# Tail of a mixture-of-experts layer: the two gated rows of a token summed by TensorE through diagonal gate matrices instead of by VectorE

## The diff under test

The gates of every tile are turned into two 128 x 128 diagonal matrices by ScalarE (a copy of the identity scaled by the gate of each row), 16 in all, after the last block. For each tile TensorE multiplies the two gathered row buffers by their diagonals and accumulates both in PSUM, two banks of 512 columns, with two pairs of banks in turn. VectorE adds each bank to alpha x. A gather now waits for TensorE's products of the tile four before it, and ScalarE's throw-away output goes always to one PSUM buffer.

```diff
--- before.py
+++ after.py
@@ -178,7 +178,7 @@
             da_sq da_ms da_done lam_prod lam_exp rw_fill rw_evac rw_copied
             op_done op_sum ln_stat ln_norm ln_gain x1_ready x1_st x1_t x1_tev x1_half x1_half_t x1_half_tev gates_done rl_done rl_ev route_exp route_sel cnt_done
             slot_hot slot_sum up_done exp_g gate_step gated h_t h_tev down_done y_ev xg_t xg_tev
-            y_zero x1_scaled fin_sum fin_stat fin_norm fin_ready out_st gb_in ids_ready vchain achain pchain""".split()
+            y_zero x1_scaled fin_diag fin_rows fin_sum fin_stat fin_norm fin_ready out_st gb_in ids_ready vchain achain pchain""".split()
         S = {n: sem(n) for n in names}
         x_in = [sem(f"x_in{i}") for i in range(4)]
         w_arr = [sem(f"w_arr{i}") for i in range(4)]
@@ -531,6 +531,12 @@
         def sum_bufs(i):
             return mixT[:, 2 * (i % 4), :], mixT[:, 2 * (i % 4) + 1, :]
 
+        diag = region(8192, 2 * NT, P)
+
+        def row_bank(i, c):
+
+            return bank[4 + 2 * (i % 2) + c]
+
         def fin_stat(i):
 
             return [stat[:, 48 + 4 * (i % 4) + k:49 + 4 * (i % 4) + k] for k in range(4)]
@@ -720,7 +726,7 @@
 
             def token_rows(i):
                 if i >= 4:
-                    pool.wait_ge(S["fin_sum"], i - 3)
+                    pool.wait_ge(S["fin_rows"], i - 3)
                 for s in range(2):
                     pool.indirect_dma_start(sum_bufs(i)[s], None, y_d[:, :],
                                             bass.IndirectOffsetOnAxis(ap=slots[:, s, i:i + 1], axis=0)).then_inc(yg_in[i % 4], 16)
@@ -970,9 +976,16 @@
                 links[0] += 1
                 act.wait_ge(S["achain"], links[0])
 
+            for b in range(NE - 1, BLOCKS):
+                with when_used(act, used, b) if b >= NE else nullcontext():
+                    act.wait_ge(S["down_done"], b + 1)
+            for i in range(NT):
+                for s in range(2):
+                    last = A(diag[:, 2 * i + s, :], C(IDENT), ACT.Copy, scale=gates[:, s, i:i + 1])
+                last.then_inc(S["fin_diag"], 1)
             for i in range(NT):
                 mean, var, minus, rstd = fin_stat(i)
-                junk = pz[i % 2][:, :]
+                junk = pz[1][:, :]
                 if i >= 4:
                     act.wait_ge(S["fin_ready"], i - 3)
                 if i < NT - 1:
@@ -1462,12 +1475,10 @@
 
 
             def add_rows(i):
-                v.wait_ge(yg_in[i % 4], 32 * (i // 4 + 1))
-                s = x1[:, i, :]
-                for n, y in enumerate(sum_bufs(i)):
-                    last = STT(s, y, gates[:, n, i:i + 1], s, ALU.mult, ALU.add)
-                    if n == 0:
-                        link(last)
+                v.wait_ge(S["fin_rows"], i + 1)
+                for c in range(2):
+                    part = x1[:, i, c * 512:(c + 1) * 512]
+                    last = TT(part, part, row_bank(i, c), ALU.add)
                 last.then_inc(S["fin_sum"], 1)
 
             def finish(i):
@@ -1868,6 +1879,19 @@
                     with when_used(pe, used, b + 2) if b + 2 >= NE else nullcontext():
                         up(b + 2)
 
+            def sum_rows(i):
+                pe.wait_ge(S["fin_diag"], i + 1)
+                pe.wait_ge(yg_in[i % 4], 32 * (i // 4 + 1))
+                if i >= 2:
+                    pe.wait_ge(S["fin_sum"], i - 1)
+                for c in range(2):
+                    for n, y in enumerate(sum_bufs(i)):
+                        last = MM(row_bank(i, c), diag[:, 2 * i + n, :], y[:, c * 512:(c + 1) * 512], start=n == 0, stop=n == 1)
+                last.then_inc(S["fin_rows"], 1)
+
+            for i in range(NT):
+                sum_rows(i)
+
 
 # ---- launch ----
 _INS = ['x', 'w_in', 'w_out', 'da_lambda', 'da_subln', 'sc_conv', 'rw_mu', 'rw_vecs', 'rw_w_up', 'rw_a_up', 'rw_g_up',
```

## What the kernel has to compute

```python
x = layer_norm(ALPHA * x + mixed, ln_gain[l, 0], ln_bias[l, 0])
gate = take_along_axis(affinity, idx, axis=1)      # two experts per token
gate = gate / gate.sum(-1, keepdims=True)
ffn = sum over the two chosen experts e of gate_e * expert_e(x)
x = layer_norm(ALPHA * x + ffn, ln_gain[l, 1], ln_bias[l, 1])
```

## The kernel as it stood

| | us |
|---|---|
| median of 3 runs | 1200.99 |
| lowest and highest | 1198.8, 1201.61 |
| the profiled execution, its time | 1198.38 |
| the profiled execution, its span | 1196.6 |

### Profiler output for the unedited kernel

One profiled execution on the slowest core, in us unless ns is written; L12 is line 12 of the kernel. 1 busy time (PEld: TensorE's weight loads), 2 busy tenths in 40 slices (PEclk: granted clock), 3 DMA queues, 4 the chain that ended last, 5 costly groups with the idle time before them and its releaser, 6 DMA issues.

```text
span 1196.6 us, 18772 instructions
## 1 busy us (share of the span) xinstructions
PE 1084.0 (91%) x7806; PEld 604.4 (51%) x7806; DVE 585.9 (49%) x1022; ACT 382.0 (32%) x741; POOL 91.1 (8%) x82
## 2 busy tenths in 40 slices
PE   7999999999999988988899999999899999998800
PEld 4444434444445877767776554456655444443300
DVE  2130567470000867677599787752443232232258
ACT  0001120220002564674547555542102222211134
POOL 0011000100000101010010010010010000000050
PEclk9999999999999999998999999999789999998955
DMA  8281101000100000000003600014568999999574
GB/s 252 88 325 35 53 18 36 18 0 18 47 24 1 4 2 3 3 2 2 2 3 121 233 36 18 19 58 207 194 232 314 337 355 331 358 354 341 206 258 183
DMA packets 54439, 152.22 MB, mean 127 GB/s; under 512 B 8107, under 2 KB 32972, under 8 KB 47692
## 3 DMA queue, kind: packets, MB, share of 16 engines
q1 hardware_dynamic: 49164, 132.05, 30.4%
q0 software_dynamic: 5184, 18.88, 4.4%
HBM read 123.91 MB, written 27.00 MB: 126 GB/s over the span
## 4 chain that ended last, share of the span: by engine, by line
PE 80%; DVE 11%; DMA 4%; ACT 2%; issue 1%; SPq 1%; POOL 0%; ACTq 0%; POOLq 0%; DVEq 0%
PE pb L1524 24%; PE pb L1824 11%; PE pb L1740 9%; PE pb L1606 9%; PE pz L1848 6%; PE pb L1519 5%; PE pb L1494 3%; PE pb L1708 3%; PE pz L1679 3%; DVE arena L1168 2%; PE pz L1663 1%; DVE arena L1468 1%; PE pz L1780 1%; DMA mid<-in_moe_w_in 1%; PE pz L1747 1%
## 5 line engine op out<-in xcount | busy, mean ns | idle before, releaser
L1524 PE MATMUL pb<-arena 128*128 128x512 f32 x672 | 290.3, 593 | 2.3 <-DVE arena L1011 2.3
L1524 PEld LDWEIGHTS pb<-arena 128*128 128x128 f32 x672 | 127.1, 190 | 161.4 <-issue 159.9
L1740 PE MATMUL pb<-mid,mixT 128*128 128x512 f32 x256 | 118.5, 597 | 0.5 <-DMA mid<-in_w_out 0.5
L1606 PE MATMUL pb<-arena 64*64 64x64 f32 x2944 | 109.4, 225 | 9.5 <-DVE arena L1126 4.9
L1606 PEld LDWEIGHTS pb<-arena 64*64 64x64 f32 x2944 | 97.7, 138 | 24.4 <-DVE arena L1126 7.5
L1437 DVE TENSOR_SCALAR mixT<-mixT 128x256 f32<-128x256 f32 x20 | 5.9, 295 | 150.1 <-ACT mixT L928 110.0
L750 ACT ACTIVATE mid<-pb 128x512 f32<-128x512 f32 x26 | 15.5, 598 | 182.5 <-PE pb L1524 182.5
L1824 PE MATMUL pb<-mid,mixT 128*128 128x512 f32 (+1 forms) x160 | 65.1, 617 | 3.2 <-DMA mid<-in_moe_w_in 3.2
L1740 PEld LDWEIGHTS pb<-mid,mixT 128*128 128x128 f32 x256 | 45.2, 190 | 44.9 <-issue 43.8
L1494 PE MATMUL pb<-cst,arena 128*128 128x128 f32 x352 | 60.7, 289 | 4.0 <-ACT arena L815 2.1
L815 ACT ACTIVATE arena<-pb 128x512 f32<-128x512 f32 (+3 forms) x96 | 46.4, 483 | 42.8 <-PE pb L1494 42.4
(11 more groups left out here) (263 smaller groups left out, 1576.8 us busy)
## 6 DMA issues: line engine op xcount, KB each, us to landing
mid<-in_moe_w_in SPq DMA_DIRECT2D x10, 2048.0 KB, 13.9
arena<-in_w_in SPq DMA_DIRECT2D x21, 512.0 KB, 3.9
vt<-in_moe_w_in SPq DMA_DIRECT2D x5, 2048.0 KB, 14.8
arena<-in_moe_w_in SPq DMA_DIRECT2D x5, 2048.0 KB, 14.7
mid<-in_moe_w_down SPq DMA_DIRECT2D x10, 1024.0 KB, 9.3
y_d<-mixT SPq DMA_DIRECT2D x20, 512.0 KB, 9.6
arena<-in_moe_w_down SPq DMA_DIRECT2D x9, 1024.0 KB, 9.2
qk<-in_moe_w_in SPq DMA_DIRECT2D x8, 1024.0 KB, 12.8
```

The lines of the kernel that those rows point to most:

```text
L1524: last = MM(o, wring[:, t % 4, k, :], xT[:, k, half * 512:(half + 1) * 512], start=k == 0, stop=k == KD - 1)
L1606: mm = MM(o[hs, q, :], lhs, rhs, start=first, stop=final)
L1740: last = MM(bank[6 + c], mixT[:, k, i * P:(i + 1) * P], wout[k][:, c * 512:(c + 1) * 512], start=n == 0, stop=n == 7)
```

## Expected

The prediction took VectorE to bound the tail from the first gathered rows to the last store. A gain of 9.8 us less about 4.9 us lost at the head gave about -5 us: 1196.0 us, range 1192.5 to 1200.0.

## On the chip

The edit hardly moved the run time (-0.32%).

| | before | after |
|---|---|---|
| median, us | 1199.60 | 1194.72 |
| lowest and highest, us | 1196.38, 1202.51 | 1187.94, 1199.97 |
| runs | 20 | 20 |
| the profiled execution, its span, us | 1196.6 | 1186.1 |
| from the last block's copy (start of its last VectorE instruction) to the end, us | 58.9 | 54.9 |

The ratio of the two is 0.9968, with a 95% interval of 0.9955 to 0.9981: 3.8 us less, between 2.3 and 5.4. The medians themselves lie 4.9 us apart, within that interval. The two profiled executions differ by 10.5 us, and that is not the change: 6.5 us of it lie ahead of the last block, whose last VectorE copy starts at 1137.68 us before and at 1131.17 us after. In the tail they differ by 4.0 us.

The account below looks back on a forecast made before the run.

Parts of the forecast that it names:

- eight sums on VectorE, shorter by: Tail: half-width additions from PSUM replace 2.61 us of gated additions, taking about 1.2 us from each tile, 9.8 us in all.
- first sum later than the rows by: Head of the tail: VectorE waits for the first tile's four products on TensorE, a cost of 3.6 us.
- wait between first and second sum, after less before: Head of the tail: VectorE waits 2.1 us for the second tile's products, where it lost 0.8 us before.
- VectorE paces the tail, ScalarE hides behind it: From first gathered rows to last store: VectorE's period near 3.85 us stays above ScalarE's 3.3 us per tile.
- Two additions of about 0.68 us from PSUM: Each tile's sum on VectorE: two half-width additions at about 0.68 us, some 1.35 us, replace 2.61 us.
- The first tile's products at the low clock take 3.6 us: Head of the tail: at 1.2 GHz four 512-column products start 0.85 us apart, about 3.6 us, paid in full.
- Products at the low clock fit under VectorE's period: Tail, each tile: TensorE's products at 1.2 GHz take about 3.6 us, under VectorE's 3.85 us.
- the other side: Tail: late rows and low-clock products keep the period at 5.0 us, ending at about 1204.7 us; chance of slower 0.09.
- Transfers stay just ahead of VectorE: Tail: gathers, at 0.99 of capacity when it begins, stay just ahead of VectorE, with less room under a shorter period.

## Looking back

### Why the prediction was right in its outcome and wrong about TensorE's products

**The main cause.** The tail got about 4 us shorter because VectorE, which paces it, does two additions of 512 columns from PSUM for each tile (1.28 us together) instead of two gated ones of 1024 columns (2.61 us). Its period fell from 5.03 us to 3.71 us. That is worth 8 x 1.31, about 10.5 us, and 6.5 us of it were given back at the head, where VectorE now waits for TensorE. With VectorE's old sum put back, and the diagonals and the products still made, the kernel took 1.0001 (0.9986 to 1.0016) of the time before: the gain does not come from moved code or from the stages ahead. One part was not separated. In the changed kernel a row buffer is released by TensorE's products and not by VectorE's sum, and the run with the old sum took that back too. For the last tile the gather was issued at 1159.78 us, where the sum it would have waited for ended near 1161.4; so some of the gain, by an estimate up to 1.6 us, may need the earlier release as well as the shorter sum.

The forecast was 1196.0 us, about 5 us less than before, with a chance of 0.66 for a gain of over 0.3%. The median came to 1194.72 us, and the ratio gives 0.32%, with an interval (0.19 to 0.45%) that reaches to both sides of 0.3%. The balance of the tail from the two profiles, in us, against what was forecast:

| | forecast | measured |
|---|---|---|
| eight sums on VectorE, shorter by | 9.8 | 10.5 |
| first sum later than the rows by | 3.6 | 5.18 |
| wait between first and second sum, after less before | 2.1 - 0.8 | 2.07 - 0.80 |
| sum | -4.9 | -4.0 |

That the total came out so near is in part luck: the gain was taken 0.7 us too small, and the two costs at the head together 1.6 us too small.

**VectorE paces the tail, ScalarE hides behind it: held.** In the changed kernel VectorE ran with no pause of over 0.11 us from the second sum (1152.68 us) on, and ScalarE waited some 0.5 us a tile for it.

**Two additions of about 0.68 us from PSUM: held.** A row of another stage of the kernel before, an addition of 128x512 from PSUM at 684 ns, gave the price; 681 ns was measured. The forecast's own terms, 2.61 less 1.35 us for eight tiles, make 10.1 us and not the 9.8 that it put down; the rest up to 10.5 is that the two additions overlap a little and take 1.28 us together.

**The first tile's products at the low clock take 3.6 us: wrong, and this is the term that was mis-sized.** It measured 5.18 us in one profile and 5.40 in another. The forecast counted four matmuls of 512 columns, 0.85 us apart, from rows of a stage where each product covers half of the array's columns and two run side by side. The trace has 64 matmuls for the 32 products of the tail: a float32 product of 512 columns is two matmuls, 0.43 us apart at 2.4 GHz and 0.86 us at 1.2 GHz. The kernel before had it too, with 16 matmuls in 3.65 us for eight calls in its last block. A tile thus costs TensorE 8 x 0.43 = 3.43 us at the high clock and 8 x 0.86 = 6.9 us at the low one. The first tile took 5.2 us only because the granted clock rose from 0.50 to 1.00 some 3 us after its first product. The Trainium skill says in "FP8 and Floating Point Precision" (section TensorE Precision Notes) that true float32 takes four passes through the array. The trace agrees: an estimate from it, 4 x 512 columns at 2.4 GHz, is 0.85 us, and the product measures two matmuls 0.43 us apart.

**Products at the low clock fit under VectorE's period: wrong, and it went well for a reason that the forecast did not give.** At the low clock 6.9 us do not fit under 3.71. What saved the change is the clock: TensorE worked from the first rows on without a pause until it had to wait for the last ones, the granted clock rose to 1.00 within the first tile and was 1.00 in every stretch from 1148 to 1172 us, and 3.43 us do fit, with 0.3 us to spare. That the wait between the first and the second sum came out as forecast, 2.07 against 2.1 us, is luck for the same reason: a tile's 3.6 us was meant for the low clock, and happens to lie near the 3.43 us that it takes at the high one. The price of not fitting was measured: with each tile's products made twice, which costs 6.9 us at the high clock, VectorE waited 3.06 us for every tile from the third on, the period was 6.86 us and the kernel took 1218.15 us against 1199.83 for the kernel before on the same chip. The 1204.7 us that the forecast gave for the other side, with the period kept at 5.0 us, was thus too kind as well.

**The clock sets the price of the head: shown.** With a dummy product in each of the ten unused block positions, the granted clock was 1.00 when the first tile's products began; they took 3.71 us instead of 5.2 to 5.4, and from the first products to the end it was 40.4 us instead of 42.0 to 42.8. The whole kernel took 0.9959 (0.9941 to 0.9978), no clear gain over the change alone, because the dummies made TensorE come 2.2 us late to the rows. Five dummies in a row ahead of the first tile, in another run, began at the low clock and delayed it by more than 5 us; the clock was up by then, and the first tile took 3.71 us there too. The Trainium skill, in "TensorE: Matmul & The Clock Gate" (section What's actually happening), has the engine at 1.2 GHz after idling and at 2.4 GHz once busy, and says that the moment of the rise varies between runs; the traces agree, with 5.18 and 5.40 us for the same eight matmuls.

**Transfers stay just ahead of VectorE: held, barely.** In both profiles of the changed kernel TensorE paused before the last tile's products, 1.33 and 1.31 us, until the last rows came. In the first the last sum was 0.11 us behind VectorE's pace, in the second VectorE waited 0.59 us for it. A further shortening of VectorE's work would meet both the last rows and TensorE's 3.43 us.

**What is not explained.** Twenty runs of the changed kernel spread over 12 us (1187.94 to 1199.97), twenty of the kernel before over 6 us. In the two profiles of the changed kernel the last block's copy starts at 1131.17 and 1136.92 us, so most of their difference lies ahead of the tail, where no computation was changed. Its cause was not looked into.

### What to carry to other kernels

Work moved off the engine that paces a stage is worth its time there less the wait that the new engine puts ahead of the first result; work out that head by itself, with the new engine's clock as it is at that moment. Count an operation on TensorE in matmul records of the same type and shape, and not by lines of the program: float32 products were two records each here, and that decided whether a tile fitted under the pace. Where it fits by 0.3 us only, price the case in which it does not fit: here it cost 26 us of tail against 4 won.

### What the hardware showed that was not expected

TensorE, in the run with five extra products, needed 11.66 us after the last block to walk past the ten unused block positions without running an instruction. ScalarE needed 7.68 us from its own last work to the first diagonal, and GpSimd 0.15 to 0.17 us from one branch of its chain to the next. The Trainium skill gives about 108 ns for a compare-and-branch in "Advanced Engine Details and Errata" (section Control Flow Timing). GpSimd's rows are above that, with an entry of 0.04 to 0.05 us and 0.11 us behind it; no run here shows what else a step holds:

```profile
1135.43 0.05 POOLq L521
1135.48 0.11 issue
1135.60 0.05 POOLq L521
1135.65 0.11 issue
```

TensorE lost the high clock before the rows came because it ran nothing: the last block's matmuls ended at 1131.1 us with the clock at 1.00, and it was at 0.50 from 1135 us on. These are the stretches of TensorE in the changed kernel (busy us, PEclk, DMA share, GB/s):

```profile
1129.00:1131.00 2.00, 2.00 (x10) 1.00 0.21 80
...
1135.00:1137.00 2.00, 0.00 (x0) 0.50 0.02 4
```

The rows came 13.02 us after the last block, so TensorE would have been idle without the walk too; what the walk takes away is the time in which extra products could have kept it busy.
